# Short convolution mixer: the second pair of projections in seven half products, in every other turn

## What was changed

In the even turns 2 to 14 (`is_double`) Z and G are also made as one block product, with the seven half products Q1 to Q7 over the same halves of inputs and tokens, from forms of new sums R1 to R4, of Z and of half of G (G22). The fourteen products of such a turn follow each other in one list. Z and G of these turns are joined by VectorE from four more snapshots of ScalarE. The other turns keep their products; some forms, sums and loads next to a double turn change their place in the order, and steps, forms and sums are counted by tables.

```diff
+DOUBLE_STEPS = ["P5", "Q2", "P1", "P3", "P6", "Q5", "P7", "Q1", "P4", "Q6", "Q3", "Q7", "P2", "Q4"]
+def is_double(j):
+    return 1 < j < TURNS and j % 2 == 0
...
+def forms_made(j):
+    own = [(j, f) for f in (["R1", "S3", "A22", "R2", "R4", "R3"] if is_double(j) else ["G", "A22"])]
+    late = [(j, "G22")] if is_double(j) else []
+    if j == TURNS:
+        return own
+    following = ["S1", "S4", "S2", "A"] if is_double(j + 1) else ["S1", "S2", "S4", "A", "S3"]
+    return own + [(j + 1, "Z")] + late + [(j + 1, f) for f in following]
...
@@ loads (SyncE) @@
             for j in range(2, TILES):
-                for f in ("Z", "A", "A22", "G"):
+                for f in ("Z", "A", "G", "A22") if is_double(j) else ("A", "Z", "A22", "G"):
                     load_part(j, f)
...
@@ ScalarE @@
+            def double_turn(j):
+                form_high(j, "R1")
+                snapshot(j, "y")
+                form_high(j, "S3")
+                snapshot(j, "s")
+                form_high(j, "A22")
+                snapshot(j, "t")
+                form_high(j, "R2")
+                snapshot(j, "y2")
+                form_high(j, "R4")
+                snapshot(j, "u")
+                form_high(j, "R3")
+                snapshot(j, "s2")
+                form_high(j + 1, "Z")
+                form_high(j, "G22")
+                snapshot(j, "t2")
+                form_high(j + 1, "S1")
+                form_high(j + 1, "S2")
+                snapshot(j, "u2")
+                silu_z1(j)
+                form_high(j + 1, "S4")
+                form_high(j + 1, "A")
+                first_tap1(j)
+                form_high(j + 1, "S3")
...
@@ VectorE @@
+            def double_turn(j):
+                row, dec = row_of(j)
+                n = 3 * (j // 2 - 1)
+                form_low(j, "R1")
+                form_low(j, "S3")
+                sum_r2(j)
+                sum_r3(j)
+                sum_r4(j)
+                form_low(j, "A22")
+                corner12(j)
+                form_low(j, "R2")
+                form_low(j, "R4")
+                corner22(j)
+                form_low(j, "R3")
+                cache_row(j)
+                dve.wait_ge(snap_done, SNAP[j, "s2"])
+                dve.wait_ge(sl_done, j)
+                dve.tensor_tensor(zr[:, 0:TH], bank[1][:, 0:TH], snap_in["s2"], ALU.add).then_inc(pair2_done, 1)
+                dve.wait_ge(form_lo, FORM[j, "R3"])
+                sums_of(j + 1)
+                form_low(j + 1, "Z")
+                form_low(j, "G22")
...
+                dve.tensor_tensor(zr[:, TH:T], bank[0][:, 0:TH], snap_in["t2"], ALU.add).then_inc(pair2_done, 1)
+                form_low(j + 1, "S1")
+                dve.wait_ge(pair2_done, n + 2)
+                dve.tensor_tensor(zr, zr, r1, ALU.mult).then_inc(zr_done, 1)
+                form_low(j + 1, "S2")
+                dve.wait_ge(snap_done, SNAP[j, "u2"])
+                dve.tensor_tensor(u[:, TH:T], snap_in["u2"], snap_in["y2"], ALU.add).then_inc(pair2_done, 1)
+                dve.wait_ge(sl_done, j + 1)
+                dve.tensor_tensor(c2, th[:, :], r1, ALU.mult).then_inc(slr_done, 1)
...
+                corner11(j)
+                form_low(j + 1, "S4")
...
+                form_low(j + 1, "A")
+                dve.wait_ge(step_done, STEP[j, "Q4"])
+                dve.scalar_tensor_tensor(u[:, 0:TH], bank[2][:, 0:TH], -1.0, r2[:, 0:TH], ALU.mult, ALU.mult).then_inc(cg_free, 1)
...
                 conv1(j)
+                gate1(j)
                 form_low(j + 1, "S3")
...
@@ TensorE @@
+            def double_turn(j):
+                pe.wait_ge(c12_done, j - 1)
+                product(j, "P5", "S1", 0, 5, fhi[:, 1, :, :], flo[:, 1, :, :], True)
+                pe.wait_ge(zr_done, j)
+                product(j, "Q2", "Z", 512, 1, block_of(hhi, 1, 0), block_of(hlo, 1, 0), True)
+                pe.wait_ge(c21_done, j - 1)
+                product(j, "P1", "A", 0, 4, block_of(hhi, 0, 0), block_of(hlo, 0, 0), True)
...
+                pe.wait_ge(snap_done, SNAP[j, "t2"])
+                product(j, "Q7", "R3", 0, 2, fhi[:, 2, :, :], flo[:, 2, :, :], False)
+                pe.wait_ge(c11_done, j - 1)
+                product(j, "P2", "A", 512, 6, block_of(hhi, 1, 0), block_of(hlo, 1, 0), True)
+                pe.wait_ge(snap_done, SNAP[j, "u2"])
+                product(j, "Q4", "G22", 0, 2, t4hi, t4lo, False)
```

More of the change, by code:

```diff
@@ L84 @@
 PARTS = 3, 1, 2, 0
[L85 to L90, removed]
-TURNS = TILES - 1
-PLACE = {"Z": 0, "G": 1, "A": 2, "A22": 3}
-OUT_SLOT, OUT_PLACE = (1, 2, 0, 3), (0, 2, 1, 3)
+TURNS = TILES - 1
@@ new lines, with numbered @@
+SINGLE_STEPS = ["Z", "P1", "P5", "P2", "P6", "P3", "P7", "G", "P4"]
+DOUBLE_STEPS = ["P5", "Q2", "P1", "P3", "P6", "Q5", "P7", "Q1", "P4", "Q6", "Q3", "Q7", "P2", "Q4"]
+def is_double(j):
+    return 1 < j < TURNS and j % 2 == 0
+def numbered(lists):
+    return {item: n + 1 for n, item in enumerate(item for part in lists for item in part)}
+STEP = numbered([(j, what) for what in (DOUBLE_STEPS if is_double(j) else SINGLE_STEPS)] for j in range(1, TILES))
+SNAP = numbered([(j, what) for what in (["y", "s", "t", "y2", "u", "s2", "t2", "u2"] if is_double(j) else ["s", "y", "t", "u"])]
+                for j in range(1, TILES))
@@ new lines @@
+SUM = numbered([(j, what) for what in ["S1", "S3", "S2", "S4"] + (["R1", "R2", "R3", "R4"] if is_double(j) else [])]
+               for j in range(1, TILES))
+def forms_made(j):
[5 more added lines that the diff above has]
+    return own + [(j + 1, "Z")] + late + [(j + 1, f) for f in following]
@@ new lines @@
+MADE = [[(1, f) for f in ("Z", "A", "S1", "S2", "S4", "S3")]] + [forms_made(j) for j in range(1, TILES)]
+FORM = numbered(MADE)
+FULL = [item for part in MADE for item in part if item[1] in ("Z", "A", "G")]
+HALF = [item for part in MADE for item in part if item[1] not in ("Z", "A", "G")]
+SUM_BUFFER = {"R1": "S1", "R2": "S2", "R3": "S3", "R4": "S4"}
+USED_LAST = {"A": "P2", "S1": "P5", "S2": "P6", "S4": "P3", "S3": "P7", "A22": "P4",
+             "R1": "Q5", "R2": "Q6", "R4": "Q3", "R3": "Q7", "G22": "Q4", "G": "G"}
@@ L94 @@
+PLACE = {"Z": 0, "G": 1, "G22": 1, "A": 2, "A22": 3}
+OUT_SLOT = (FULL.index((TURNS, "A")) % 2, 2 + HALF.index((TURNS, "S4")) % 4 // 2,
+            FULL.index((TURNS, "G")) % 2, 2 + HALF.index((TURNS, "A22")) % 4 // 2)
+OUT_PLACE = 0, 2, 1, 3
 CHUNKS = OUT1 + 16
@@ L216, in hybrid_step @@
         snap_in = {"s": sqs[:, 3, 0:TH], "t": sqs[:, 3, TH:T], "y": yob[:, 0:TH], "u": sample[:, KT * T + 512:KT * T + 512 + TH]}
+        snap_in.update({"s2": ybuf2[:, 7, 0:TH], "t2": ybuf2[:, 7, TH:T], "y2": ybuf2[:, 6, 0:TH], "u2": ybuf2[:, 6, TH:T]})
         xin2 = cst0[:, :, :, :].rearrange("p t b k -> p (t b k)")[:, 256:256 + TH]
@@ L293, in hybrid_step @@
         zr_done, tapa_done = sem("zr_done"), sem("tapa_done")
+        pair2_done = sem("pair2_done")
         turnstile, turnstile_p = sem("turnstile"), sem("turnstile_p")
@@ L310, in form_of @@
         def form_of(buf, j, f):
-            if f in FULL:
-                return buf[:, (3 * (j - 1) + FULL.index(f)) % 2, :]
-            i = (5 * (j - 1) + HALF.index(f)) % 4
+            if (j, f) in FULL:
+                return buf[:, FULL.index((j, f)) % 2, :]
+            i = HALF.index((j, f)) % 4
             return buf[:, 2 + i // 2, i % 2 * 512:(i % 2 + 1) * 512]
-        def form_no(j, f):
-            return 8 * (j - 1) + (ORDER if j > 1 else ORDER1).index(f) + 1
         def form_free(eng, j, f):
[L320 to L324, removed]
+            ring, n = (FULL, 2) if (j, f) in FULL else (HALF, 4)
+            i = ring.index((j, f)) - n
+            if i < 0:
                 eng.wait_ge(proj_done, IN1 + {"Z": 1, "A": 2, "S1": 3, "S2": 3, "S4": 4, "S3": 4}[f])
             else:
-                eng.wait_ge(step_done, 9 * (j - 2) + STEP[{"Z": "P2", "A": "G", "S1": "P6", "S2": "P3", "S4": "P7", "S3": "P4"}[f]])
+                before, g = ring[i]
+                last = ("Q1" if is_double(before) else "Z") if g == "Z" else USED_LAST[g]
+                eng.wait_ge(step_done, STEP[before, last])
         def raw_turn(place, j):
@@ L332, in form_src @@
         def form_src(j, f):
-            if f in SUM:
-                return sums[f]
-            return raw[:, PLACE[f], 512:1024] if f == "A22" else raw[:, PLACE[f], :]
+            if f not in PLACE:
+                return sums[SUM_BUFFER.get(f, f)]
+            return raw[:, PLACE[f], 512:1024] if f in ("A22", "G22") else raw[:, PLACE[f], :]
         def y_slot(r):
@@ L346, in y_slot_free @@
             if r < 4:
-                eng.wait_ge(step_done, 9 * (TURNS - 1) + STEP["P5"])
+                eng.wait_ge(step_done, STEP[TURNS, "P5"])
                 return
@@ L355, in y_slot_free @@
             if used < 0:
-                eng.wait_ge(step_done, 9 * TURNS)
+                eng.wait_ge(step_done, len(STEP))
             else:
@@ L401, in load_part @@
                 if j > 1:
```

(164 more changed lines are left out.)

## The computation

```python
def short_conv_mixer(h, buf, w_in, conv_w, w_out):   # h: (tokens, 1024), w_in: (1024, 4 * 2048)
    proj = h @ w_in
    bg = proj[..., :D_SC]
    cg = proj[..., D_SC:2 * D_SC]
    xin = proj[..., 2 * D_SC:3 * D_SC]
    z = proj[..., 3 * D_SC:]
    conv, new_buf = causal_dwconv(cg * xin, buf, conv_w)
    y = bg * conv * jax.nn.silu(z)
    return y @ w_out, new_buf
```

## Where the time went without the edit

| | before |
|---|---|
| time, median of 3 runs | 889.49 us (884.04 to 890.08) |
| profiled execution: its time | 885.11 us |
| profiled execution: span | 883.4 us |
| PE busy | 861.0 us (97%), 7205 matmuls |
| DVE busy | 687.1 us (78%) |
| ACT busy | 477.1 us (54%) |
| granted TensorE clock, mean | 0.995 |
| turns of the second mixer | from about 457 us to about 782 us of the span |

### One profiled run, no edit

How to read it: one execution, slowest core, us unless ns; L and a number is a source line. 1 busy time by engine, 2 the same in 40 slices (tenths; PEclk the granted TensorE clock), 3 DMA queues, 4 the chain that set the end, 5 groups by cost and what they waited for, 6 DMA issues and landing times.

```text
span 883.4 us, 18649 instructions
## 1 busy us (share of the span) xinstructions
PE 861.0 (97%) x7205; PEld 848.5 (96%) x7205; DVE 687.1 (78%) x1149; ACT 477.1 (54%) x937; POOL 146.8 (17%) x95
## 2 busy tenths in 40 slices
PE   5999999999999999999999999999999999999997
PEld 4999999999999999998999999999999999999996
DVE  4589899969997899997897777777777777774534
ACT  6568668455873576665754444444444444543434
POOL 5404531334143322650000000000000000000000
PEclk9999999999999999999999999999999999999998
DMA  7336636554555437634513333333333333333302
GB/s 175 100 119 196 178 107 206 151 171 117 169 177 164 127 96 220 195 99 133 158 49 96 97 98 99 101 104 102 102 101 105 102 102 104 106 92 101 94 1 97
DMA packets 163023, 108.43 MB, mean 123 GB/s; under 512 B 5000, under 2 KB 155152, under 8 KB 162368
## 3 DMA queue, kind: packets, MB, share of 16 engines
q1 hardware_dynamic: 123876, 76.15, 30.5%
q10 hardware_dynamic: 38756, 30.61, 11.3%
q0 software_dynamic: 304, 0.48, 0.3%
HBM read 95.35 MB, written 12.14 MB: 122 GB/s over the span
## 4 chain that ended last, share of the span: by engine, by line
PE 74%; DVE 8%; issue 3%; ACT 2%; DMA 1%; POOLq 0%; DVEq 0%; POOL 0%; ACTq 0%
PE pair L2467 20%; PE bank L2457 17%; PE pair L2130 14%; PE pair L2190 8%; PE pair L2400 5%; PE bank L2400 5%; DVE acc L1375 2%; PE bank L2130 1%; PE bank L2283 1%; PE bank L2268 1%; DVE wlo L1245 1%; DVE ybuf L1405 1%; DVE em L1469 1%; PE bank L2030 1%; DMA abc<-a_rows 1%
## 5 line engine op out<-in xcount | busy, mean ns | idle before, releaser
L2130 PE MATMUL pair<-hhi,whi 128*128 128x260 f32 x656 | 135.4, 288 | 0.6 <-DVE acc L1375 0.6
L2130 PE MATMUL pair<-hhi,wlo 128*128 128x260 f32 x656 | 132.4, 283 | 0.0
L2130 PE MATMUL pair<-hlo,whi 128*128 128x260 f32 x656 | 132.0, 283 | 0.0
L2130 PEld LDWEIGHTS pair<-hhi,whi 128*128 128x128 f32 x656 | 101.6, 190 | 2.4 <-DVE acc L1375 1.4
L2130 PEld LDWEIGHTS pair<-hlo,whi 128*128 128x128 f32 x656 | 101.6, 189 | 0.0
L2130 PEld LDWEIGHTS pair<-hhi,wlo 128*128 128x128 f32 x656 | 101.4, 189 | 0.0
L1125 ACT ACTIVATE whi<-raw 128x1024 fp32r<-128x1024 f32 (+1 forms) x60 | 57.1, 951 | 78.5 <-PE pair L2467 71.5
L2467 PE MATMUL pair<-hhi,wlo 128*128 128x260 f32 x480 | 96.7, 283 | 0.0
L2467 PE MATMUL pair<-hlo,whi 128*128 128x260 f32 x480 | 96.6, 283 | 0.0
L2467 PE MATMUL pair<-hhi,whi 128*128 128x260 f32 x480 | 96.6, 282 | 0.0
L629 ACT ACTIVATE whi<-raw 128x1024 fp32r<-128x1024 f32 x60 | 63.2, 1053 | 40.2 <-DMA raw<-in_ssd_w_in 35.2
(11 more groups left out here) (334 smaller groups left out, 2220.1 us busy)
## 6 DMA issues: line engine op xcount, KB each, us to landing
raw<-in_sc_w_in SPq DMA_DIRECT2D x64, 512.0 KB, 5.2
raw<-in_ssd_w_in SPq DMA_DIRECT2D x40, 512.0 KB, 4.0
abc<-a_rows ACTq DMA_DIRECT2D x16, 512.0 KB, 4.3
sample<-in_state_ssm ACTq DMA_DIRECT2D x16, 512.0 KB, 4.3
out_new_ssm_s<-sample ACTq DMA_DIRECT2D x16, 512.0 KB, 5.4
raw<-in_ssd_w_out SPq DMA_DIRECT2D x16, 512.0 KB, 3.9
raw<-in_sc_w_out SPq DMA_DIRECT2D x16, 512.0 KB, 3.9
sample<-bc_rows ACTq DMA_DIRECT2D x4, 1024.0 KB, 6.2
```

The lines of the kernel that those rows point to most:

```text
L2130: mm = pe.matmul(b, w[:, slot, k * P:(k + 1) * P], h[:, k, cols], start=(k == 0 and i == 0), stop=(k == KT - 1 and i == 2))
```

## Forecast, written ahead of the run

The prediction took TensorE to set the time in the changed stage. From 889.5 us it took off 10.1 us of matmuls and added 7 x 0.85 us of waits, giving 885.3; it predicted 885 us, range 877.5 to 893.

## On the chip

Change in run time: +0.81%.

| | before | changed |
|---|---|---|
| time, median of 6 runs each | 888.70 us (884.04 to 890.08) | 895.88 us (894.29 to 896.90) |
| ratio to before, 95% interval | | 1.0081 (1.0065 to 1.0097) |
| profiled execution: time, span | 885.11, 883.4 us | 895.86, 894.1 us |
| matmuls | 7205 | 7121 |
| PE, DVE, ACT busy | 861.0, 687.1, 477.1 us | 857.5, 719.1, 495.4 us |

The kernel has 84 matmuls less and is 7.2 us slower (5.8 to 8.6 by the interval). The windows of the changed kernel answer to the earlier trace rows: the same 43.40 us now hold 2.18 us without a matmul, and VectorE is busy 3.2 us longer. Columns: window, us, then PE, PEld, DVE, ACT, POOL, clock, DMA share, GB/s.

A forecast was written before the change was run, and what follows sets the result against it.

The forecast's parts named there:

- 10.1 us of matmuls saved: TensorE in the changed stage: 168 half products instead of 180, 1.44 us a turn, 10.1 us in seven turns.
- 0.85 us lost in each of seven pairs of turns: TensorE's loss while P6 waits in each single turn, some 0.8 to 1 us, summed as 7 x 0.85.
- within 1%: Outcome for the whole kernel's time: within 1% of before, chance 0.62; faster by over 1% 0.27, slower 0.11.
- VectorE gets 5.4 us more work in a double turn: VectorE, double turn: added forms, sums and joins make 21.8 us of work against 20.2 us of matmuls.
- VectorE idles one to two microseconds before the sums of the next turn: VectorE, double turn: next turn's sums wait one to two idle microseconds for a transfer issued behind the form of A22.
- the single turn, 5 us idle on VectorE, absorbs the rest: VectorE leaves the double turn about 4 us later; the single turn's 5 us idle absorbs what P6's wait does not.
- P6 waits 0.8 to 1 us in a single turn: Single turn: ScalarE takes P6's snapshot only after a silu whose input comes about 4 us late; P6 waits 0.8 to 1 us.
- the strongest way to the other side: Transfers land 2 us later than counted, G22 and snapshot late, TensorE loses 2.5 us a pair: 897 us; no own chance given.

## Review

### Why the prediction was wrong

The prediction was 885 us, with 877.5 to 893 as the range: 10.1 us of matmuls saved, 0.85 us lost in each of seven pairs of turns. The change as made took 895.88 us against 888.70, that is 0.81% slower. This is still within 1%, to which 0.62 was given, but on the other side and above the range.

Main cause, shown: in the changed kernel the raw tile of A22, one buffer reused in every turn, closes a chain that holds no matmul. VectorE forms A22, SyncE then loads the next A22 (in a double turn behind a load of Z), VectorE waits for it with its first sum, works through its list, and forms A22 again. The chain takes 44.54 us a pair of turns, and the 348 matmuls take 41.87. With that one transfer cut to an eighth and all of VectorE's work kept the kernel took 878.41 us; with the form and the load of A22 moved ahead, no work removed, it took 879.93 us, both against 886.43 us for the kernel before on the same chip. In ratios this takes back 1.65% and 1.54% of the time, some 14 us.

Point by point:

- Said: the change removes 12 matmuls in each of seven turns, 10.1 us. Nearly right in size: with the A22 transfer short, a pair of turns took (699.98 - 574.45) / 3 = 41.84 us between its first sums, 1.48 us under the 43.32 of before. The kernel took 8.0 us less than before (5.4 to 9.4 by its interval); why not the full 10.1, no run shows.
- Said: VectorE gets 5.4 us more work in a double turn, and a pair of turns still has room for it. Right within reach: with the A22 transfer short VectorE was busy 37.6 us in a pair, against 32.8 before and 38.3 forecast. As volume it did fit.
- Said: VectorE idles one to two microseconds before the sums of the next turn, waiting for the A22 transfer. The wait was named and undersized: 2.95 us. In the kernel before, the form of A22 ended at 549.91 and the first sum came at 554.18, 4.27 us later; in the changed kernel this was 5.91 us, as the diff puts the load of Z directly ahead of that of A22. The landing took 5.73 us. With the Z transfer of the double turns cut to an eighth it took 4.1 to 4.8 us and the kernel 888.88 us (ratio 1.0018); with A22 issued ahead of Z, and ahead of G in the other turns, 886.76 us (ratio 0.9994). Timeline of VectorE of the kernel before:

```profile
549.22 0.69 DVE L1878 TENSOR_TENSOR wlo<-raw,whi 128x512 fp32r<-128x512 f32 x1 [0.89 <-ACT whi L1125]
```

- Said: the single turn, 5 us idle on VectorE, absorbs the rest. This is the step that failed. That idle time was not slack. A part of it is a wait for the next A22, and that transfer starts only when VectorE, already late, has formed the old one. So the single turn waited 2.68 us again (1.04 before) and handed its lateness on. In the sum this is the term of 0.85 us a pair: by the trace 2.67 us a pair were lost, and by the times 17.3 us in all (the 10.1 of the matmuls plus the 7.2 added), which is 2.5 us for each of seven pairs.
- Said: P6 waits 0.8 to 1 us in a single turn, as ScalarE takes its snapshot only after the silu. It did, 1.07 us on average. But it was in the main a symptom: with the snapshots ahead of the silu this wait went, another before P1 came, and the kernel took 892.81 us, a ratio of 1.0075 beside 1.0081.
- Said, as the strongest way to the other side: the transfers land 2 us later than counted, G22 and the snapshot are both late, TensorE loses 2.5 us a pair, 897 us. This was held for the unlikely side, and its waits and its loss are what happened: up to 1.1 us before Q4 beside as much before P6. But its reason was not the one that acted. The first sum came some 1.6 us later after the form of A22 than before, not the 2 us on which the prediction made it depend; the closed chain hands the delay on from turn to turn. That the two numbers lie so close, 897 and 895.88, is partly luck. The prediction went through the lists once and did not ask whether a pair of turns ends as late as it began.

The Trainium skill, "DMA: Bandwidth & Descriptors", section "Queues, rings and completion order", says that each DMA engine consumes descriptors in the order of its ring. The trace agrees: in the changed kernel A22, issued 0.6 us behind Z, landed 5.73 us after its issue. With the order turned round A22 took 4.4 us, and Z, now second, 5.97 us. The same page, section "Anatomy of one DMA — SWDGE (gpsimd) path", says that DMA engines do not wait on semaphores; the wait is the issuing sequencer's, before dispatch. The runs agree for SyncE: with A22 formed earlier but its load still listed behind Z's, the tile was free at 574.45 and the load left at 576.83, when the sum that Z's load awaits was done, and the kernel took 900.76 us.

### What to carry to other kernels

When an engine that is not the bottleneck gets more work, look for the waits inside its idle time. If such a wait is for a transfer that this engine itself releases, there is a chain that closes without the bottleneck engine, and it must be summed round once (work, hand-overs and landing) against the bottleneck's period; its idle time is not slack. Free the tile of the load that is awaited first as early as the list allows, and place that load ahead of every load whose own condition comes later. Here the order alone gave a ratio of 0.9994, the early form alone 1.0143, both 0.9927. The load that is now second lands later (5.97 us here), so look at who waits for it.

A stall is seen where the slack is smallest. Taking away that hand-over moves the stall; compare the total before believing in it.

### What the runs showed of the hardware

With only the form of A22 moved ahead (900.76 us) TensorE stood 2.49 us before one Q4 (at 633.38), after 0.31 us at 627.73. From 634.43 on the matmuls followed each other every 0.22 us, where they had done so every 0.12 us, and by 638 every 0.12 us again: the lower and the higher of the clock's two levels, 1.2 and 2.4 GHz. The granted clock of the two stretches below, 0.87 and 0.85, is a mean of both. In the changed kernel, where the stalls were 1.1 us at most, the windows of the stage show 1.00 throughout.

```profile
624.00:630.00 6.00, 5.69 (x47) 5.49 (x46) 1.22 (x3) 2.19 (x4) 0.00 (x0) 1.00 0.49 133
630.00:636.00 6.00, 3.51 (x24) 3.33 (x23) 5.97 (x11) 2.38 (x6) 0.00 (x0) 0.87 0.16 45
636.00:642.00 6.00, 6.00 (x45) 6.00 (x45) 5.05 (x11) 2.40 (x5) 0.00 (x0) 0.85 0.66 185
642.00:650.00 8.00, 8.00 (x69) 8.00 (x68) 7.47 (x14) 4.11 (x7) 0.00 (x0) 1.00 0.34 96
```

The three stretches of 6 us before these, at full clock, hold 52 matmuls each, counting those at the edges; the stretch after the stall, busy throughout, held 45. The transfer awaited there had taken 7.01 us, the longest of this kernel's loads in the stage; why, no run here shows.
